# Six banks for the first transpositions, the norm's weight row from a broadcast column, and the gates' low rank projected between the first q and k halves

**Profile.** One profiled execution on the slowest core, in us unless ns is written; L12 is line 12 of the kernel. 1 busy time (PEld: TensorE's weight loads), 2 busy tenths in 40 slices (PEclk: granted clock), 3 DMA queues, 4 the chain that ended last, 5 costly groups with the idle time before them and its releaser, 6 DMA issues.

```text
span 2795.1 us, 36818 instructions
## 1 busy us (share of the span) xinstructions
PE 2702.9 (97%) x13518; PEld 2322.2 (83%) x13518; DVE 1916.0 (69%) x1926; ACT 1617.9 (58%) x1479; POOL 222.3 (8%) x241
## 2 busy tenths in 40 slices
PE   7999999999999999957999999999999999999997
PEld 6888888888888888846888888888888888888886
DVE  6534425454564324367888888888888888888887
ACT  6232233353442322325777777787778778877786
POOL 0011010100101111000000000000000000000010
PEclk8999999999999999978999999999999999999998
DMA  4133351521525443357999999999999999999996
GB/s 121 49 98 71 66 97 36 104 76 54 103 53 132 86 103 107 134 218 264 373 385 377 391 374 385 379 388 372 383 379 390 372 385 376 391 372 384 378 392 278
DMA packets 253891, 689.96 MB, mean 247 GB/s; under 512 B 18444, under 2 KB 75916, under 8 KB 253808
## 3 DMA queue, kind: packets, MB, share of 16 engines
q1 hardware_dynamic: 227968, 622.01, 59.7%
q0 software_dynamic: 25840, 66.80, 10.9%
HBM read 634.22 MB, written 54.53 MB: 246 GB/s over the span
## 4 chain that ended last, share of the span: by engine, by line
PE 53%; DVE 2%; DMA 0%; issue 0%; ACT 0%; DVEq 0%; POOL 0%; POOLq 0%; ACTq 0%
PE e_gate_ps L2228 17%; PE e_up_ps L2228 17%; PE e_y_ps L2206 17%; PE e_turn L2182 1%; PE e_turn L2166 1%; DVE e_part L2035 0%; DVE e_top_at L2047 0%; DVE e_top L2046 0%; DMA e_xg<-h_mid,e_token_next 0%; DVE e_silu L2049 0%; DVE e_act L2049 0%; DVE e_raw L2088 0%; DMA out_dram<-e_raw 0%; ACT e_part L1955 0%; DVE e_xg L2142 0%
## 5 line engine op out<-in xcount | busy, mean ns | idle before, releaser
L2035 DVE TENSOR_TENSOR e_part<-e_raw,e_part 128x2048 fp32r<-128x2048 f32 (+2 forms) x576 | 1196.7, 2111 | 176.1 <-ACT e_part L1955 174.4
L1955 ACT ACTIVATE e_part<-e_raw 128x2048 fp32r<-128x2048 f32 (+2 forms) x576 | 1008.8, 1773 | 309.8 <-PE e_y_ps L2206 168.2
L105 PE MATMUL m_proj<-m_hT,m_w_part 128*128 128x512 f32 (+1 forms) x2352 | 557.1, 394 | 4.9 <-DVE m_hT L907 3.1
L105 PEld LDWEIGHTS m_proj<-m_hT,m_w_part 128*128 128x128 f32 (+1 forms) x2352 | 440.3, 188 | 98.5 <-DVE m_hT L907 3.7
L2206 PE MATMUL e_y_ps<-e_part,e_actT 128*128 128x512 f32 x2112 | 497.8, 392 | 0.1
L2228 PE MATMUL e_gate_ps<-e_part,e_xgT 128*128 128x512 f32 (+1 forms) x2304 | 496.1, 373 | 0.6 <-DVE e_xgT L2040 0.6
L2228 PE MATMUL e_up_ps<-e_part,e_xgT 128*128 128x512 f32 (+1 forms) x2304 | 489.0, 371 | 0.0
L2228 PEld LDWEIGHTS e_gate_ps<-e_part,e_xgT 128*128 128x128 f32 x2304 | 422.6, 188 | 61.8 <-issue 1.0
L2228 PEld LDWEIGHTS e_up_ps<-e_part,e_xgT 128*128 128x128 f32 x2304 | 421.6, 188 | 59.9
L2206 PEld LDWEIGHTS e_y_ps<-e_part,e_actT 128*128 128x128 f32 x2112 | 392.6, 188 | 79.8 <-issue 0.5
L887 DVE TENSOR_TENSOR m_w_part<-m_w_raw,m_w_part 128x1024 fp32r<-128x1024 f32 (+1 forms) x93 | 112.7, 1218 | 144.8 <-ACT m_w_part L550 144.8
(11 more groups left out here) (280 smaller groups left out, 1834.8 us busy)
## 6 DMA issues: line engine op xcount, KB each, us to landing
e_raw<-in_w_down_dram SPq DMA_DIRECT2D x160, 1024.0 KB, 7.3
e_raw<-in_w_gate_dram SPq DMA_DIRECT2D x128, 1024.0 KB, 7.8
e_raw<-in_w_up_dram SPq DMA_DIRECT2D x128, 1024.0 KB, 8.6
e_raw<-in_w_gate_dram SPq DMA_DIRECT2D x64, 768.0 KB, 8.9
e_raw<-in_w_up_dram SPq DMA_DIRECT2D x64, 768.0 KB, 6.1
m_w_raw<-in_w_in_dram SPq DMA_DIRECT2D x64, 512.0 KB, 4.7
ret_sum<-m_stage POOLq DMA_DIRECT2D x64, 256.0 KB, 4.7
gla_sum<-m_stage POOLq DMA_DIRECT2D x64, 256.0 KB, 4.7
```

Source lines behind the costliest of these rows:

```text
L105: last = nc.tensor.matmul(out, x_at(x[xi], kc), w_at(w[wi], kc), start=start and kc == 0 and (xi, wi) == (0, 0), stop=stop and kc == chunk ...
L1955: nc.scalar.activation(part[k % PARTS][0][:, 0:size(k)], raw[k % RAW][:, 0:size(k)], ACT.Copy).then_inc(w_high, 1)
L2035: nc.vector.tensor_tensor(part[k % PARTS][1][:, 0:size(k)], raw[k % RAW][:, 0:size(k)], part[k % PARTS][0][:, 0:size(k)], ALU.subtract).th ...
```

**Old kernel.**

| what | us |
|---|---|
| median of 3 runs | 2797.84 |
| lowest and highest run | 2795.88, 2797.85 |
| profiled execution, its own time | 2797.05 |
| its span in the profile | 2795.1 |
| TensorE matmul busy in the span | 2702.9 |
| VectorE busy | 1916.0 |
| ScalarE busy | 1617.9 |

**Task.**

```python
h = _rmsnorm(x, norm_mix)          # x: 1024 tokens x 1024
proj = h @ w_in
rq, rk, rv, rg, gq, gk, gv, gr, ga, gate_logits = split(proj)
rq, rk = _rope(rq, positions) * RET_DK ** -0.5, _rope(rk, positions)
ret = retention(rq, rk, rv)                        # 4 heads, both directions
ga_f, ga_b = split(ga)                             # 16 columns each
la_f = log_sigmoid(ga_f @ gla_gate_w_fwd + gla_gate_b_fwd) / 16.0
la_b = log_sigmoid(ga_b @ gla_gate_w_bwd + gla_gate_b_bwd) / 16.0
gla = gated(gq, gk, gv, la_f, la_b)                # 4 heads, both directions
x = x + merge(ret, gla, gate_logits) @ w_out
x = x + experts(_rmsnorm(x, norm_ffn))
return _rmsnorm(x, norm_final)
```

**Modification.** Tile transpositions of the first norm go round six banks: the two `work` banks and the four of `out`, which the values use later. The weight row is made of eight small matmuls with a broadcast column of `mix_gain` as stationary operand and the identity as moving one; the diagonal matrices are gone. The low rank's block becomes the third, and its two halves are projected after the first and after the second pair of q and k halves. The loads and the order of ScalarE's and VectorE's work in the opening change with it; in head 3 the low rank's work is gone.

```diff
-        if hd == HEADS - 1:
-            low = [("L", 0, 0), ("L", 0, 1)]
-            return [*s[0:2], low[0], *s[2:4], low[1], *s[4:6], fill[0], s[6], z[0], fill[1], z[1], fill[2], z[2], fill[3],
-                    z[3]]
...
-    blocks = [("A", 0, 0), ("A", 0, 1)]
-    units = [("M", 0, 0), ("M", 0, 1)] + [("A", 0, i) for i in range(4)]
+    blocks = [("A", 0, 0), ("A", 0, 1), ("L", 0, 0)]
+    FIRST = [("A", 0, 0), ("A", 0, 1), ("L", 0, 0), ("A", 0, 2), ("A", 0, 3), ("L", 0, 1)]
+    units = [("M", 0, 0), ("M", 0, 1)] + FIRST
...
         def work_bank(u):
+            if u[0] == "N":
+                n = nth_work[u] % 6
+                return work[n][:] if n < 2 else out[:, 2 * n - 4:2 * n - 2, :].rearrange("p a e -> p (a e)")
             return work[nth_work[u] % 2]
...
-            sp.dma_start(cst[:, 0:P], consts[:, 0:P]).then_inc(gain_in, 16)
             with nc.allow_non_contiguous_dma(reason="a column of gains"):
                 sp.dma_start(mix_gain[:], norm_mix).then_inc(gain_in, 16)
             for t in range(NT):
                 sp.dma_start(x_sb[:, t, :], x[0, t * P:(t + 1) * P, :]).then_inc(x_in[t], 16)
-                if t in (2, 3):
-                    load(t - 2)
+                if t == 0:
+                    sp.dma_start(cst[:, 0:P], consts[:, 0:P]).then_inc(gain_in, 16)
+                if t == 3:
+                    load(0)
+                    load(1)
...
             square(0)
             root(0)
-            square(1)
-            root(1)
             for u in (("M", 0, 0), ("M", 0, 1)):
                 wait_proj(act, u)
                 proj_took(nc.scalar.activation(mix_row[:, u[2] * HALF:(u[2] + 1) * HALF], proj_bank(u)[:], ACT.Copy), u)
+            square(1)
+            root(1)
             square(2)
+            h_high_of(0)
             square(3)
-            h_high_of(0)
             root(2)
             h_high_of(1)
             split_high()
+            split_high()
             h_high_of(2)
-            square(4)
             h_high_of(3)
+            for t in range(4, NT):
+                square(t)
+            root(3)
             split_high()
-            square(5)
-            square(6)
-            square(7)
-            root(3)
             h_high_of(4)
             h_high_of(5)
             take_first_qk(0)
             h_high_of(6)
             h_high_of(7)
             take_first_qk(1)
-            split_high()
...
+            take_rank(0)
             take_first_qk(2)
             split_high()
             take_first_qk(3)
+            split_high()
+            take_rank(1)
...
-            dve.wait_ge(gain_in, 32)
-            for kc in range(KC):
-                ins = nc.vector.tensor_scalar(diag[:, kc, :], ident, mix_gain[:, kc:kc + 1], None, ALU.mult)
-            ins.then_inc(diag_done, 1)
             root_of_x(0)
-            root_of_x(1)
             for u in (("M", 0, 0), ("M", 0, 1)):
                 wait_proj_taken(dve, u)
             norm_x(0)
+            root_of_x(1)
             norm_x(1)
+            h_low_of(0)
             root_of_x(2)
-            h_low_of(0)
             norm_x(2)
+            norm_x(3)
             h_low_of(1)
-            norm_x(3)
             split_low()
             h_low_of(2)
             h_low_of(3)
@@
             norm_x(4)
             norm_x(5)
+            split_low()
             h_low_of(4)
...
             whole_turns()
-            split_low()
+            low_of_rank(0)
             take_turns(first, second)
             split_low()
             decay_rates()
+            split_low()
+            low_of_rank(1)
             take_turns(third)
             bound_angles()
...
             def begin_work(u):
-                n = nth_work[u]
-                if n >= 2:
-
-                    pe.wait_ge(work_taken[n % 2], n // 2)
-                return work[n % 2]
+                n, behind = nth_work[u], 6 if u[0] == "N" else 2
+                if n >= behind:
+
+                    pe.wait_ge(work_taken[n % 2], (n - behind) // 2 + 1)
+                return work_bank(u)
...
             def spread_gain():
-                pe.wait_ge(diag_done, 1)
+                pe.wait_ge(gain_in, 32)
                 for half in range(2):
-                    u = ("M", 0, half)
-                    nc.tensor.matmul(begin_proj(u)[:], ones[:],
-                                     diag[:, 4 * half:4 * half + 4, :].rearrange("p c n -> p (c n)"), start=True, stop=True
-                                     ).then_inc(proj_done, 1)
+                    dst = begin_proj(("M", 0, half))
+                    for c in range(4):
+                        kc = 4 * half + c
+                        last = nc.tensor.matmul(dst[:, c * P:(c + 1) * P], mix_gain[:, kc:kc + 1].to_broadcast([P, P]),
+                                                ident, start=True, stop=True)
+                    last.then_inc(proj_done, 1)
...
-            for i in range(4):
-                project_qk(0, i)
+            for kind, _, i in FIRST:
+                if kind == "L":
+                    project_low(i)
+                else:
+                    project_qk(0, i)
```

More of the change, by code:

```diff
@@ L153, in mixer @@
             blocks += [("B", hd, 0), ("B", hd, 1)]
-        if hd == HEADS - 1:
-            units += [("L", 0, 0), ("L", 0, 1)]
-            blocks += [("L", 0, 0)]
         if hd + 1 < HD:
@@ L242, in mixer @@
         mix_row = at("mix_row", stage_at, 0, [P, D])
-        diag = at("diag", area_at, 4096, [P, KC, P])
-        ones = at("ones", area_at, 5120, [P, P])
+        ones = at("ones", area_at, 5120, [P, 1])
         qk_raw = at("qk_raw", area_at, 0, [P, 2, SEQ])
@@ L276, in mixer @@
         gain_in = sem("gain_in")
-        diag_done = sem("diag_done")
         ones_ready = sem("ones_ready")
@@ L604, in take_qk, with take_rank @@
                     proj_took(nc.scalar.activation(qk_raw[:, w, at], proj_bank(u)[:], ACT.Copy, scale=scale), u)
+            def take_rank(half):
+                u = ("L", 0, half)
+                wait_proj(act, u)
+                nc.scalar.activation(low_stack[0:STACKED, half * HALF:(half + 1) * HALF], proj_bank(u)[0:STACKED, :],
+                                     ACT.Copy).then_inc(low_high, 1)
             def take_v(hd, m):
@@ L771, in _ @@
                         light(u)
[L772 to L776, removed]
                     elif u[0] == "Z":
                         read_gate(nxt, u[2])
-                    if u[0] in "AR" and u[2] % 2 or u == ("L", 0, 1):
+                    if u[0] in "AR" and u[2] % 2:
                         split_high()
@@ L1144, in decay_rates, with low_of_rank @@
                 ins.then_inc(tables_done, 1)
+            def low_of_rank(half):
+                u = ("L", 0, half)
+                dve.wait_ge(low_high, half + 1)
+                at = (slice(RANKS, 2 * RANKS), slice(half * HALF, (half + 1) * HALF))
+                proj_took(nc.vector.tensor_tensor(low_stack[at], proj_bank(u)[RANKS:2 * RANKS, :], low_stack[at],
+                                                  ALU.subtract), u)
             nc.vector.memset(ones[:], 1.0).then_inc(ones_ready, 1)
-            dve.wait_ge(gain_in, 32)
-            for kc in range(KC):
-                ins = nc.vector.tensor_scalar(diag[:, kc, :], ident, mix_gain[:, kc:kc + 1], None, ALU.mult)
-            ins.then_inc(diag_done, 1)
             root_of_x(0)
-            root_of_x(1)
             for u in (("M", 0, 0), ("M", 0, 1)):
@@ L1203, in split_gates @@
                     nc.vector.memset(gate_raw[:], 0.0).then_inc(ones_set, 1)
[L1205 to L1211, removed]
             for hd in range(HD):
@@ L1251, in after_fill @@
                         rope(nxt, u[2])
-                    elif u[0] == "L":
-                        low_of_rank(u[2])
-                    if u[0] in "AR" and u[2] % 2 or u == ("L", 0, 1):
+                    if u[0] in "AR" and u[2] % 2:
                         split_low()
@@ L1555, in _ @@
             spread_gain()
-            pe.wait_ge(gain_in, 32)
             for t in range(4):
                 turn_x(t)
-            for i in range(4):
-                project_qk(0, i)
+            for kind, _, i in FIRST:
[3 more added lines that the diff above has]
+                    project_qk(0, i)
             for hd in range(HD):
@@ L1608, in _ @@
                         project_lit(u)
-                    elif u[0] == "L":
-                        project_low(u[2])
                     else:
```

**Effect.** The kernel needs nearly the same time, 0.14% less.

| | before | after |
|---|---|---|
| median of 20 runs, us | 2796.66 | 2793.18 |
| lowest and highest run, us | 2795.83, 2797.91 | 2791.93, 2793.82 |
| span of the profiled execution, us | 2795.1 | 2790.5 |

The ratio of after to before is 0.9986, with a 95% interval of 0.9980 to 0.9992: 3.5 us saved, with an interval of about 2.2 to 5.6 us.

A forecast was written before the change was run, and what follows sets the result against it. In the opening, TensorE was taken to be bound by what VectorE hands it. Earlier projection 1, filled gap 1.6 and sooner clock 1 sum to 3.6 us off 2797.84, so 2794.2 us, range 2788.5 to 2798.5.

The forecast's parts named there:

- The step of the first projection: Opening: with no bank wait (1.84 us ahead of tile 3) and VectorE's new order, the first q projection starts about 1 us earlier.
- The step of the clock: Opening: an earlier dense stretch of TensorE work may raise the clock sooner, counted as 1 us.
- The step that the wait for tile 4 stays as it is: Opening: TensorE's 1.00 us wait stays about the same, because the squares of tiles 4 to 7 still stand before it.
- The filled gap: Opening, ahead of the second half's projections: the low rank's first half fills TensorE's 1.62 us idle time, counted as 1.6 us.
- That head 3 returns just what the opening pays: Low rank's projection is moved, not saved: 11.8 us leave head 3, where TensorE does not idle between neighbours.
- The shorter gain setup: Opening, weight row: left out of the sum, since the identity lands behind the first x tile and the row comes no earlier.
- The rival: Keys' transposition idles after the projections because rotary tables and rotation come late: 8 us cost, 2802 us; slower by over 0.2%: 0.07.

**Why the prediction was right in its sum, and where its steps missed.**

Forecast were 2794.2 us, 3.6 us below the reference time then known (2797.84 us, median of 3 runs), and most likely a change within 0.2%; measured were 2793.18 us, 3.5 us or 0.12% below the kernel before.

**The main cause is the six banks.** With two banks put back and all else changed, the kernel took 2796.0 us against 2793.2; with six banks alone, the kernel before fell from 2796.7 to 2794.1 us. That is 2.6 to 2.8 of the 3.5 us; all the rest of the change, run with two banks, took off 0.7 us, which its interval can't tell from nothing. With two banks a transposition stood still until VectorE had taken an earlier tile's low half (5.5 us of such waits before, none after). The Trainium skill, page "PSUM — Partial Sum Buffer", section "PSUM bank collisions raise a hardware error", says why such a wait can't just be dropped: two engines in one bank and quadrant at once is an error, so another bank is the way out; no run here shows the error.

**The step of the first projection was mis-sized.** It was forecast about 1 us earlier, because VectorE still had four tiles to norm and eight low halves to write; of the bank waits it named 1.84 us, where the three together are 5.5. It came 2.1 us earlier, 25.84 to 23.75. With six banks alone it was 2.5 us, under VectorE's old order, about 0.4 us of it from an x tile that landed earlier in that trace. VectorE's list had idle time in it that came back from the bank wait: a late transposition delays ScalarE's high half, and this delays VectorE's low half. For tile 3 before the change, ScalarE's row and then VectorE's:

```profile
23.56 0.60 ACT L569 ACTIVATE m_hT<-m_work 128x512 fp32r<-128x512 f32 x1 [1.29 <-PE m_work L1414]
```

```profile
24.19 0.69 DVE L907 TENSOR_TENSOR m_hT<-m_work,m_hT 128x512 fp32r<-128x512 f32 x1 [1.30 <-ACT m_hT L569]
```

After the change VectorE writes tile 3's low halves with no idle time ahead:

```profile
22.37 1.28 DVE L906 TENSOR_TENSOR m_hT<-m_work,m_hT 128x512 fp32r<-128x512 f32 x2
```

**The step of the clock missed: it was counted at 1 us and was worth nothing.** The first 12 matmuls did get faster, 5.46 to 4.45 us, as the granted clock rose from 1.2 to 2.4 GHz earlier, at about 26.9 us instead of 31.9 (before, its mean from 30 to 32 us was 0.52, with the levels 0.5 and 1.0). But the wait for tile 4 behind them grew from 1.00 to 1.48 us. The comparison is the kernel with only the low rank put back in head 3: its clock rose later, its 12 matmuls took 5.46 us, and it waited 0.47 us. 4.45 + 1.48 and 5.46 + 0.47 are both 5.93 us: the normed tile 4 ends this stretch, whatever the clock does.

**The step that the wait for tile 4 stays as it is failed in two ways.** In length it changed, as just said. And what sets it moved: the squares of tiles 4 to 7 come behind the high halves of the first tiles on ScalarE, so they follow the banks too. ScalarE's square of tile 7, the last one before tile 4's norm, in the timeline of before and then of after:

```profile
28.32 1.06 ACT L557 ACTIVATE m_junk<-m_x 128x1024 f32<-128x1024 f32 x1
```

```profile
25.71 1.06 ACT L554 ACTIVATE m_junk<-m_x 128x1024 f32<-128x1024 f32 x1
```

2.61 us earlier, and tile 4's transposition is 2.61 us earlier (32.29 to 29.68). In all six traces (before, after, and four kernels with one part of the change put back or taken alone) that transposition starts 3.97 or 3.98 us after this square, with the clock up or not. So the 1 + 1 us forecast for start and clock came as 2.6 us by one path: banks, high halves, squares, norm of tile 4.

**The filled gap was right.** The low rank's first half was forecast to fill the 1.62 us gap ahead of the second half's projections. The gap is gone after, and with the low rank back in head 3 it is there again at 1.62 us, with 2794.2 us against 2793.2. The intervals of these two times overlap, so the gap in the trace carries this.

**That head 3 returns just what the opening pays was off by 0.4 us.** Head 3 returned 10.67 us and the opening paid 11.1. The trace shows one new wait of TensorE there, 0.20 us for VectorE's states ahead of the first gate's product, where fewer projections now lie between the state products. By the starts this place lost more than its wait: from the last state products (432.31 us) to that gate's product (434.40 us) are 2.09 us, where with the low rank back in head 3 the next product started 1.53 us after the same row. The rest of the account was not traced.

**The shorter gain setup was rightly left out as a gain, but in the traces it is a loss.** With the old weight row the first norm began at 8.77 us instead of 10.03, and the first projection at 22.48 instead of 23.75. Two other kernels with the new row began the first norm at 9.65 and 9.66 us, so the loss is 0.9 to 1.3 us there. Against the kernel with six banks alone, whose tile 4 is transposed at 29.67 us, the rest of the opening with the old row brought 28.40; the new row put it back to 29.68. The median with the old row was 2792.3 us against 2793.2, and the intervals overlap, so a loss in time is likely and not shown.

**The rival did not come about.** The keys' transposition was feared to wait for late rotary tables; it ran at 86.54 us with no idle time ahead, right behind the values' projection. The step of the tables on VectorE that was feared to be late did come later, at 65.05 us instead of 58.38, but VectorE's last step of the keys' rotation ended at 79.6 us (78.39 and 1.23), 6.9 us before the transposition. The late step after the change:

```profile
65.05 1.23 DVE L1123 SCALAR_TENSOR_TENSOR m_curve<-m_tmp,m_curve 128x1024 f32<-128x1024 f32 x1
```

The sum in the trace: 2.6 us at tile 4 and 1.6 us of gap, less 0.4 us in head 3, is 3.8 us. The first output of head 3 stands at 447.19 us, where the timeline of before has 451.20: 4.0 us. The 0.2 us between belong to the gap: by the starts of its neighbouring rows it shrank by 1.9 us (43.22 to 45.88 before, 40.63 to 41.42 after). The time fell by 3.5 us, which its interval of 2.2 to 5.6 us can't tell from 4.0. That the forecast of 3.6 us came so near is in part luck: at tile 4 2.6 us came instead of 2, the gap gave somewhat more than 1.6, and neither the 0.4 us of head 3 nor the late weight row was in the sum.

**What to carry to other kernels.**

Where one engine fills a bank that two others empty, count the waits for the bank by their releaser: when a producer is released by a consumer of an earlier tile, try more banks that are idle at that time. Here they alone were worth 2.6 us, without any reordering, as all three engines came to work earlier. A faster stretch ahead of a wait is worth nothing until you have checked that what ends the wait moves too. And work without near dependencies that runs unhindered anywhere is best put where the engine idles, but it is worth only the gap, and the place it leaves may have needed it as filler.

**What the runs showed of the hardware that was not expected.**

The granted clock rose at different distances from the first projection. The windows view of two stretches (the second number and the one behind it are the length and TensorE's busy time, and the granted clock stands ahead of the last two numbers), of the changed kernel and then of the kernel with the low rank back in head 3:

```profile
25.00:28.00 3.00, 3.00 (x10) 2.18 (x9) 0.74 (x5) 2.67 (x6) 0.00 (x0) 0.68 0.67 166
```

```profile
28.00:30.00 2.00, 1.53 (x8) 0.81 (x8) 2.00 (x2) 0.01 (x1) 0.00 (x0) 0.74 0.00 0
```

With the levels 0.5 and 1.0 these means put the rise at about 26.9 us and at about 29.0 us, 3.2 us after the first projection's start at 23.75 and 5.7 us after the one at 23.37, though TensorE did the same work up to there. The Trainium skill, page "TensorE: Matmul & The Clock Gate", section "Part 1: The HAM clock gate (the "warmup" mystery)", says that the number of slow matmuls at a start differs between runs of one kernel. These two traces, of two kernels with the same work up to there, agree with it: in the one the clock rose before the first 12 matmuls were done (4.45 us), in the other after all 12 (5.46 us). A faster first stretch in one profile is therefore by itself no sign of a better kernel.

The product that makes the weight row did not get shorter with a broadcast column as stationary operand: it covers the same 1024 columns, in 16 matmul records that took 3.61 to 3.79 us in the three traces that have it, where the 4 of the old form took 3.41 to 3.62 us in the other three.
